# Order of the two kinds of products in TensorE's step of a chunked state-space scan

### What does this kernel compute?

```python
def step(state, inp):                       # one chunk of 128 tokens
    xc, ac, bc, cc = inp
    cum = jnp.cumsum(ac, axis=1)
    ...
    decay = jnp.exp(jnp.where(causal, seg, -jnp.inf))
    cb = jnp.einsum('bign,bjgn->bgij', cc, bc)
    y_diag = jnp.einsum('bgij,bgrij,bjgrp->bigrp', cb, decay, xc)
    y_off = jnp.einsum('bign,bgrpn->bigrp', cc, state) * jnp.exp(cum)[..., None]
    total = cum[:, -1]
    w_tail = jnp.exp(total[:, None] - cum)
    new_state = state * jnp.exp(total)[..., None, None] + jnp.einsum('bjgn,bjgr,bjgrp->bgrpn', bc, w_tail, xc)
    return new_state, y_diag + y_off
```

### Which lines change?

In `pe_scan` the four products with E come first, behind the waits for `em` and `xd`; the product with the state and its wait for `st` come behind them. The signal `yd` hangs on the last product of the step: on the product with the state for c > 0, on the fourth product with E for c = 0. The product for the next state stays last.

```diff
             b = bank(4 + q % 2)
-            if c > 0:
-                pe.wait_ge(*at("st", 3 * gr + c))
-                pe.matmul(b[:, 256:512], CTs[gr % 2][:, ck], stas[(3 * gr + c - 1) % 3][:, :], start=True, stop=True)
             pe.wait_ge(*at("em", q + 1))
             pe.wait_ge(*at("xd", q + 1))
             for r in range(4):
                 m = pe.matmul(b[:, r * 64:r * 64 + 64], Es[q % 3][:, r, :], xds[q % 2][:, 0, r * 64:r * 64 + 64],
                               start=True, stop=True)
+            if c > 0:
+                pe.wait_ge(*at("st", 3 * gr + c))
+                m = pe.matmul(b[:, 256:512], CTs[gr % 2][:, ck], stas[(3 * gr + c - 1) % 3][:, :], start=True, stop=True)
             m.then_inc(s["yd"], 1)
```

### Where does the old version spend its time?

The page is one execution under the profiler, slowest core; times in us unless marked ns, Lnnn a source line. Parts: engine busy times, 40 slices in busy tenths (PEclk is TensorE's granted clock), DMA queues, the critical chain, the costliest instruction groups (busy, mean ns, idle before and its releaser), DMA issues.

```text
span 2490.8 us, 32556 instructions
## 1 busy us (share of the span) xinstructions
PE 2258.7 (91%) x13140; PEld 1663.3 (67%) x13140; DVE 943.7 (38%) x1829; ACT 700.9 (28%) x1361; POOL 586.6 (24%) x685
## 2 busy tenths in 40 slices
PE   7999899999999989988788788787769988999999
PEld 5777788888888565554444444444448756888887
DVE  5667677767322241110000001000036585542441
ACT  4545556565221010000000000000023375431330
POOL 4443466676000111111111111111123260000000
PEclk8999999999999999999999999999989999999999
DMA  7332234343436489999999999999982201222221
GB/s 186 94 81 65 83 120 128 102 152 116 164 135 231 163 348 426 426 427 427 426 426 426 425 426 427 426 426 427 427 334 72 88 32 50 86 102 102 102 95 41
DMA packets 149592, 575.45 MB, mean 231 GB/s; under 512 B 14972, under 2 KB 75928, under 8 KB 124736
## 3 DMA queue, kind: packets, MB, share of 16 engines
q1 hardware_dynamic: 126576, 530.58, 54.0%
q0 software_dynamic: 16288, 28.98, 3.4%
q10 hardware_dynamic: 6576, 13.77, 1.8%
HBM read 562.69 MB, written 31.52 MB: 239 GB/s over the span
## 4 chain that ended last, share of the span: by engine, by line
PE 58%; DMA 29%; DVE 7%; issue 3%; ACT 2%; POOL 1%; ACTq 0%; DVEq 0%; POOLq 0%
PE ps L686 14%; PE ps L688 14%; PE ps L687 14%; DMA ringx<-in_w_expert_gate 7%; DMA ringx<-in_w_expert_up 7%; PE ps L1043 5%; DMA ringx<-in_w_expert_down 4%; DMA ring<-in_w_expert_gate 4%; PE ps L1069 3%; DMA ring<-in_w_expert_up 3%; PE ps L945 2%; PE ps L679 2%; DMA ringy<-in_w_expert_gate 2%; DMA ringy<-in_w_expert_up 2%; PE ps L791 1%
## 5 line engine op out<-in xcount | busy, mean ns | idle before, releaser
L2267 DVE TENSOR_TENSOR hid<-ps,sg 128x256 f32<-128x256 f32 x64 | 27.2, 425 | 823.7 <-issue 808.5
L686 PE MATMUL ps<-hTh,hb 128*128 128x512 f32 x576 | 236.7, 411 | 3.0 <-DVE ringr L1838 3.0
L1043 PE MATMUL ps<-ringx,gxT 128*64 128x256 f32 x1664 | 199.1, 390 | 40.6 <-DMA ringx<-in_w_expert_up 23.2
L688 PE MATMUL ps<-hTh,ringr 128*128 128x512 f32 x576 | 227.0, 394 | 0.0
L687 PE MATMUL ps<-hTl,hb 128*128 128x512 f32 x576 | 226.7, 394 | 0.0
L1629 ACT COPY ys<-ps 128x512 f32<-128x512 f32 x64 | 37.5, 586 | 621.4 <-PE ps L1069 621.4
L1043 PEld LDWEIGHTS ps<-ringx,gxT 128*64 128x64 f32 x1664 | 134.0, 135 | 113.6 <-issue 66.3
L1838 DVE TENSOR_TENSOR ringr<-ring,hb 128x1024 fp32r<-128x1024 f32 x112 | 151.6, 1355 | 92.9 <-ACT hb L1356 92.2
L2680 POOL DMA_INDIRECT gx<-h2d,rows x64 | 65.5, 1024 | 506.2 <-PE ps L679 439.4
L1043 PE MATMUL ps<-ring,gxT 128*64 128x256 f32 x1216 | 145.8, 390 | 30.4 <-DMA ring<-in_w_expert_up 20.0
L1043 PE MATMUL ps<-ringy,gxT 128*64 128x256 f32 x1216 | 145.3, 390 | 27.1 <-DMA ringy<-in_w_expert_up 17.3
(11 more groups left out here) (462 smaller groups left out, 4658.6 us busy)
## 6 DMA issues: line engine op xcount, KB each, us to landing
ringx<-in_w_expert_gate SPq DMA_DIRECT2D x26, 2048.0 KB, 45.6
ringx<-in_w_expert_up SPq DMA_DIRECT2D x26, 2048.0 KB, 46.1
ringx<-in_w_expert_down SPq DMA_DIRECT2D x25, 2048.0 KB, 46.1
ring<-in_w_expert_down SPq DMA_DIRECT2D x19, 2048.0 KB, 46.1
ring<-in_w_expert_gate SPq DMA_DIRECT2D x19, 2048.0 KB, 45.5
ring<-in_w_expert_up SPq DMA_DIRECT2D x19, 2048.0 KB, 46.0
ringy<-in_w_expert_down SPq DMA_DIRECT2D x19, 2048.0 KB, 46.1
ringy<-in_w_expert_gate SPq DMA_DIRECT2D x19, 2048.0 KB, 45.5
```

What stands on the lines that cost most here:

```text
L686: pe.matmul(o, lh, rh, start=start and n == 0, stop=False)
L688: m = pe.matmul(o, ll, rh, start=False, stop=stop and n == len(ks_) - 1)
L1043: m = pe.matmul(b[c * 64:c * 64 + 64, 0:256].rearrange("p (n j) -> p n j", j=2), gxTs[e % 2][:, k % 4, k // 4 * 64:k // 4 * 64 + 64], w4[: ...
```

### How fast was the old version?

| | |
|---|---|
| time, median of 3 runs | 2491.1 us |
| profiled execution: time, span | 2492.12 us, 2490.8 us |
| granted TensorE clock, mean | 0.99 |
| PE busy, share of the span | 2258.7 us, 91% |
| VectorE (DVE) busy | 943.7 us, 38% |
| ScalarE (ACT) busy | 700.9 us, 28% |
| GpSimd (POOL) busy | 586.6 us, 24% |
| products with the state (line 843), first and last start | 297.7 and 617.2 us |

### Faster or slower?

The edit hardly moved the run time (-0.26%).

The changed kernel takes 2484.98 us (median of 18 runs, 2481.37 to 2487.98) against 2490.99 us before (18 runs, 2488.21 to 2493.03): 6.0 us less. The ratio is 0.9974, with a 95% interval of 0.9968 to 0.9981, so between 4.7 and 8.0 us of gain at the bounds.

A forecast was written before the change was run, and what follows sets the result against it. The PE was taken to bound the scans, held by waits for the state; 7 groups times 0.74 us gives 5.2 us gained, so 2486 us. Likeliest 2486.0 us, 8 times in 10 between 2483.0 and 2489.5.

The forecast's parts named there:

- almost all of the PE's idle time there: In the scans, PE's idle time is almost all the wait for VectorE's state: 6.7 us in 14 of 24 products.
- The new wait: A PE that comes earlier meets xd; products with E begin at 441.62 at the earliest, 0.14 us after xd.
- That xd does not hang on the PE: In the scans, xd hangs on VectorE and GpSimd and not on the PE, so not all 6.7 us is gained.
- The term that was mis-sized: At the scan step that sets the pace once a group: 7 groups times 0.74 us is 5.2 us gained.
- The step that named the limit: In the scans, the wait for the state goes and the earlier PE meets xd, so not all 6.7 us is gained.
- That the gain would last: VectorE has some 12 of 50 us free, and what follows hangs on the PE; gain lasts to the end: 2486 us.
- The way to a slower kernel: xd comes last in 10 scan steps: 0.67 us each, loss 6.7 against gain about 2, about 2496 us; slower 0.05.

### Why was the prediction right, and where its size was off?

**The main cause.** The PE takes its products in the order of its program. Before, the product with the state stood first and waited for VectorE's sum, 6.7 us in 14 waits, two in each of seven groups, while the four products with the decays E behind it could not pass. (The prediction called this almost all of the PE's idle time there; the same view lists 3.9 us more, for xd of the very first chunk, which the change leaves as it was.) The change lets those four run first, and the wait for the state is gone from the trace. Two runs show that this is the cause of nearly all of the gain. With the new order but the wait for the state still ahead of all products the kernel took 2490.8 us, no less than the 2489.9 us before beside it (ratio 1.0001, 0.9992 to 1.0011); six groups of its trace were 0.9 us shorter, where the change gives 5.1 us. With the old order and the state made sooner on VectorE it took 2484.4 us (ratio 0.9979, 0.9970 to 0.9988), nearly all of the gain of 6.0 us. The Trainium skill says of TensorE in "TensorE: Matmul & The Clock Gate", under "Step-by-step: what each phase is for", that products stay in program order and only weight loads are pulled ahead. The trace agrees as to the products: those with E that have all of their operands at 441.48 us begin at 442.87, behind the product with the state at 442.36.

**The new wait.** The prediction said that a PE which comes sooner meets xd, the scaled inputs that GpSimd makes, and that the products with E can begin 0.14 us after it. Six waits for xd came up, 2.9 us in all, with 0.15 us from the end of xd to the first product at the place looked at (437.06 to 437.21). On the PE most of the time therefore comes back at a group's third chunk: on the mean of six groups its step began 0.59 us after the projection product ahead of it, and 0.11 us now. At the last chunk this distance fell only from 1.01 to 0.87 us, as the PE comes sooner and waits for xd.

**That xd does not hang on the PE.** So said the prediction, and over a whole group it is not so: xd of the last chunk ends between 10.0 and 10.3 us after the PE's first product of the second chunk, before and after the change (groups 2 to 7). What one group saves brings the next group's xd forward by as much, and without that the saving would not have added up over seven groups, as the forecast's own sum took it to.

**The term that was mis-sized.** The forecast took 0.74 us a group, the distance from the end of xd to the end of the state, seven times: 5.2 us. For the last chunk this holds: in each of the first seven groups the step began 0.88 us after the end of xd before the change, and 0.14 or 0.15 us after it now. But over six groups a group is 0.85 us shorter (266.12 to 261.03 us), so 5.9 us over seven. The 0.11 us more lies mostly at the first chunk, which the sum put at nothing. There the PE began late, by 0.2 to 0.4 us, in three of the six groups before and in one after; at one such place its products with E began at 423.90, 0.1 us after VectorE had made their decays (423.80). Why this wait comes up less often is not shown; with the new order and the wait left in front it came up in two of six.

**The step that named the limit.** The prediction took xd as what sets the pace. That is half of it: with the products no longer waiting for all of xd the kernel took 2483.6 us (ratio to before 0.9973 against the 0.9974 of the change), six groups became only 0.6 us shorter, and waits for the state of 0.22 us came up in the place of those for xd. VectorE's sum of the state is the next limit: it ends 0.74 us after xd (436.26 and 437.00), and the products with E, about 1.0 us long, do not fill the time up to it when they begin 0.33 us ahead of xd's end.

**That the gain would last.** It was forecast that VectorE has room to follow and that all that comes after hangs on the PE. In the window from 425 to 475 us VectorE is busy 39.4 of 50 us, more than the 38.0 before, and no other wait of the PE is listed in the scans. That the gain reaches the end is shown by the medians of 18 runs each, 6.0 us apart, and not by the one pair of traces: behind the scans, where nothing was changed, the five profiled executions take between 1872.6 and 1876.7 us. The reason given was too broad, as 29% of the chain of work that ended last in the kernel before is DMA, most of it the experts' weights behind the scans; why these give nothing back is not shown.

**The way to a slower kernel.** It was that xd comes last in the ten steps in which the PE did not wait for the state, and that the product with the state then adds 0.67 us behind it. This did not happen: the long wait for xd, 3.9 us in both kernels, belongs to the first chunk, which has no product with the state; the other six waits are 0.6 us at the most and stand where a wait for the state stood before.

### What carries over to other kernels?

Where an engine works in order, independent instructions of one step belong in the order in which their operands arrive, read from the timeline: one that waits first holds up all that could already run. What it gives is not the whole wait, as the next operand to arrive becomes the new limit; look up when that one ends before counting on the listed sum. The order of the producers does the same service: here VectorE's order of two blocks was worth about as much as PE's (5.5 and 6.0 us).

### What did the runs show of the hardware?

- A wait of TensorE costs about 0.16 us more here than the idle time listed for it: 0.99 us from the start of the projection's last product to the next one (441.37 to 442.36), against 0.22 us where nothing waits (435.71 to 435.93 in the kernel in which the products with the decays wait for less of xd), with 0.61 us listed. The Trainium skill says in "Perfetto Trace Analysis", under "Tensor Engine Instruction (MATMUL, LD_WEIGHTS)", that the end that the profile shows for such an instruction is estimated from its size. The trace agrees in so far as products shown with 0.39 us follow each other every 0.23 us, so that the idle time is counted from an end that a product behind would not have waited for.
- The same instruction on VectorE, the product of the decays (128x512, fp32, both inputs in SBUF), takes 1.10 us while GpSimd works on xd and 0.68 us when it hardly does; GpSimd's last part of xd takes 0.94 us beside this product and the state's first instruction, and 0.68 us with the other order on VectorE. The Trainium skill, "GPSIMD Engine Reference", section "Specifications", says that GpSimd shares its SBUF interfaces with VectorE and contends with instructions of two SBUF inputs; these durations agree with it. The gain of an order on VectorE can so be more than the reordering itself: three instructions took 1.88 instead of 2.31 us.
